# Mamba-2 mixer of a hybrid decoder layer: 512-token convolution tiles, packed decay rows, finished rows turned behind the next state products

## The diff under test

- Tiles of the convolution are one block of 128 channels by 512 tokens; there are again 48. Fifteen run ahead of the first chunk, three in each of the chunks 0 to 10. The tanh and the last VectorE operation of a tile are one instruction over 512 columns in place of two over 256.
- The decay rows: two copies of a 51-row packing (3 parts of 16 heads and three rows of log decays) stand at partitions 0 and 64; a chunk's rows come by 2 DMAs from a copy in DRAM, into one of two buffers. The mask products of a group of quarters run first, then the decay products, even quarters on rows 0 to 50, odd ones on rows 64 to 114.
- turn_x of the next chunk moves ahead of states, turn_m of the last one behind states.
- On VectorE dt_x and decay_x (the scaling by dt and by the decay) move up behind add_state, scaled moves to the end of the chunk. The weights are formed in place (L), so the exponentials of the next chunk wait for ydiag.
- On GpSimd the third tile's head and tail copies move ahead of rstd. The raw rows' output moves one chunk up, so does the first load of the next phase's weights.

```diff
-            PR = [(S, j) for S in range(8) for j in range(6)]
+            PR = [(S, j) for S in range(4) for j in range(12)]
+            AHEAD = 15
             pn = {x: n for n, x in enumerate(PR)}
...
-                return 4 if ci < 16 else 2
+                return 4
...
-                k = 3 * (ci + 3) + n
+                k = AHEAD + 3 * ci + n
...
-                        sp.wait_ge(ac_lo, ci // 4)
-                        if ci:
-                            sp.wait_ge(seg_mm, ci - 1, seg_n(ci - 1) - 1)
-                        for h in range(16):
-                            src = acs[h:96:32, c.c0:c.c0 + c.R]
-                            dst = md[16 + h:96:32, h * 128:h * 128 + c.R]
-                            e.dma_start(out=dst, in_=src).then_inc(*md_in.up(ci, h))
+                        sp.wait_ge(acd_out, 2)
+                        if ci >= 2:
+                            sp.wait_ge(seg_mm, ci - 2, seg_n(ci - 2) - 1)
+                        for d in range(2):
+                            e.dma_start(out=c.md[48 + 64 * d:51 + 64 * d],
+                                        in_=acsd.rearrange("j (q d h) t -> j q d h t", q=2, d=2)[:, :, d, :, c.c0:c.c0 + c.R]).then_inc(*md_in[ci % 2].up(ci, d))
...
+                    sp.wait_ge(ac_lo, 4)
+                    for j in range(3):
+                        e.dma_start(out=acsd[j], in_=acs[32 * j:32 * j + 16, :]).then_inc(*acd_out.up(j))
+                    for d in range(2):
+                        for j in range(3):
+                            r0 = 64 * d + 16 * j
+                            e.dma_start(out=acs2[r0:r0 + 16, :], in_=acs[32 * j:32 * j + 16, :]).then_inc(*ac2_in.up(d, j))
+                        e.dma_start(out=acs2[64 * d + 48:64 * d + 51, :], in_=acs[16:96:32, :]).then_inc(*ac2_in.up(d, 3))
...
                     def conv_proj(S, j):
                         wait_bank(pe, "P", S, j)
-                        for b in range(2):
-                            blk = 2 * j + b
-                            for kc in range(8):
-                                i = e.matmul(bank("P", S, j)[:, b * 256:(b + 1) * 256], lhsT=wx[:, kc, blk * 128:(blk + 1) * 128],
-                                             rhs=hT[:, kc, S * 256:(S + 1) * 256], start=(kc == 0), stop=(kc == 7))
+                        for kc in range(8):
+                            i = e.matmul(bank("P", S, j)[:, :], lhsT=wx[:, kc, j * 128:(j + 1) * 128],
+                                         rhs=hT[:, kc, S * 512:(S + 1) * 512], start=(kc == 0), stop=(kc == 7))
...
-                        for b in range(2):
-                            for i_ in range(4):
-                                i = e.matmul(bank("Q", S, j)[:, b * 256:(b + 1) * 256], lhsT=diagW[:, 2 * j + b, i_, :], rhs=rawb[sl][:, b, i_:i_ + 256],
-                                             start=(i_ == 0), stop=(i_ == 3))
+                        for i_ in range(4):
+                            i = e.matmul(bank("Q", S, j)[:, :], lhsT=diagW[:, j, i_, :], rhs=rawb[sl][:, i_:i_ + 512],
+                                         start=(i_ == 0), stop=(i_ == 3))
...
                     def segs(ci, qs):
                         c = Chunk(ci)
-                        pe.wait_ge(md_in, ci, 15)
+                        pe.wait_ge(ac2_in, 1, 3)
+                        pe.wait_ge(md_in[ci % 2], ci, 1)
                         for q in qs:
-                            hs = slice(q * c.hq, (q + 1) * c.hq)
-                            out = bank("sg", ci, q)[c.rs, 0:512].rearrange("p (h l) -> p h l", h=c.hq)
+                            out = bank("sg", ci, q)[c.rs, 0:4 * c.R].rearrange("p (h l) -> p h l", h=4)
                             wait_bank(pe, "sg", ci, q)
-                            e.matmul(out, lhsT=c.acs, rhs=c.md[:, hs, :], start=True, stop=False)
-                            e.matmul(out, lhsT=idb[c.rs, c.rs], rhs=c.NEG.unsqueeze(1).to_broadcast([c.R, c.hq, c.R]),
+                            e.matmul(out, lhsT=idb[:, c.rs], rhs=c.NEG.unsqueeze(1).to_broadcast([128, 4, c.R]), start=True, stop=False)
+                        for q in qs:
+                            ks = slice(64 * (q % 2), 64 * (q % 2) + 51)
+                            e.matmul(bank("sg", ci, q)[c.rs, 0:4 * c.R].rearrange("p (h l) -> p h l", h=4), lhsT=c.acs[ks], rhs=c.md[ks, q // 2],
                                      start=False, stop=True).then_inc(*seg_mm.up(ci, q))
 
...
-                                    i = e.matmul(bank("yd", ci, g)[c.rs, (h % 8) * 64:(h % 8 + 1) * 64], lhsT=c.wT[:, h, :], rhs=xdtv[:, h, :], start=False, stop=(h % 2 == 1))
+                                    i = e.matmul(bank("yd", ci, g)[c.rs, (h % 8) * 64:(h % 8 + 1) * 64], lhsT=c.L[:, h, :], rhs=xdtv[:, h, :], start=False, stop=(h % 2 == 1))
...
-                    conv_mm(*PR[8])
+                    conv_mm(*PR[AHEAD - 1])
                     for ci in CH:
                         if pair_of(ci, 0):
                             conv_proj(*pair_of(ci, 0))
-                        if ci:
-                            turn_m(ci - 1)
                         ydiag(ci)
                         if ci == 16:
                             sample_out(15)
...
                         if 1 <= ci < 16:
                             sample_out(ci - 1)
                         if ci < 16:
+                            turn_x(ci + 1)
                             states(ci)
+                        if ci:
+                            turn_m(ci - 1)
                         if pair_of(ci, 1):
                             conv_proj(*pair_of(ci, 1))
-                        if 13 <= ci < 16:
-                            raw_rows(ci - 13)
+                        if 12 <= ci < 15:
+                            raw_rows(ci - 12)
                         if ci < 16:
-                            turn_x(ci + 1)
                             segs(ci + 1, range(2))
                         if pair_of(ci, 0):
                             conv_mm(*pair_of(ci, 0))
-                        if ci < 15:
+                        if ci < 16:
                             segs(ci + 1, range(2, 4))
                         if pair_of(ci, 2):
                             conv_proj(*pair_of(ci, 2))...
-                        e.copy(out=rawb[n % 2][:, :, 3:259], in_=bank("P", S, j)[:, :].rearrange("p (b t) -> p b t", b=2)).then_inc(*raw_set.up(S, j))
+                        e.copy(out=rawb[n % 2][:, 3:515], in_=bank("P", S, j)[:, :]).then_inc(*raw_set.up(S, j))
...
-                        for b in range(2):
-                            i = e.activation(out=thc[n % 2][:, b * 256:(b + 1) * 256], in_=bank("Q", S, j)[:, b * 256:(b + 1) * 256], func=AF.Tanh,
-                                             bias=cbh[:, 2 * j + b:2 * j + b + 1])
-                        i.then_inc(*cth.up(S, j))
+                        e.activation(out=thc[n % 2], in_=bank("Q", S, j)[:, :], func=AF.Tanh, bias=cbh[:, j:j + 1]).then_inc(*cth.up(S, j))
...
-                            act.wait_ge(wT_set, ci - 1, 1)
+                            act.wait_ge(ydiag_mm, ci - 1, 1)
...
-                            dve.wait_ge(yoff_mm, 2 * S - 3, 1)
-                        for b in range(2):
-                            blk = 2 * j + b
-                            i = e.scalar_tensor_tensor(out=xbcs[S % 2][:, blk, :], in0=bank("Q", S, j)[:, b * 256:(b + 1) * 256], scalar=cbh[:, blk:blk + 1],
-                                                       in1=thc[sl][:, b * 256:(b + 1) * 256], op0=ALU.add, op1=ALU.mult)
-                        i.then_inc(*xbc.up(S, j))
+                            dve.wait_ge(yoff_mm, 4 * S - 5, 1)
+                        elif S == 1:
+                            dve.wait_ge(ac2_in, 1, 3)
+                            dve.wait_ge(acd_out, 2)
+                            dve.wait_ge(scv_tr, 1)
+                        e.scalar_tensor_tensor(out=xbcs[S % 2][:, j, :], in0=bank("Q", S, j)[:, :], scalar=cbh[:, j:j + 1],
+                                               in1=thc[sl], op0=ALU.add, op1=ALU.mult).then_inc(*xbc.up(S, j))
...
+                    decay_x(0)
                     weights(0, range(2))
-                    decay_x(0)
-                    conv_out(*PR[8])
+                    conv_out(*PR[AHEAD - 1])
                     for ci in CH:
                         outputs(ci)
                         if ci < 16:
                             add_state(ci)
+                            dt_x(ci + 1)
+                        if ci < 15:
+                            decay_x(ci + 1)
                         gate(ci)
                         if ci < 16:
-                            dt_x(ci + 1)
                             weights(ci + 1, range(1))
                         if pair_of(ci, 0):
                             conv_out(*pair_of(ci, 0))
                         if ci < 16:
                             weights(ci + 1, range(1, 2))
-                            if ci < 15:
```

(116 more changed lines are left out.)

83 lines of the change are left out of this document (31 added, 52 removed).

## The computation

```python
def _causal_conv(xbc, prev, w, bias):          # 1536 channels, 4 taps
    xp = jnp.concatenate([prev, xbc], axis=1)
    y = xp[:, 0:L] * w[0] + ... + xp[:, 3:3 + L] * w[3]
    return jax.nn.silu(y + bias), xp[:, -3:]

# per chunk of 128 tokens, 16 heads of 64 channels, 2 groups, state 128
x = xf * dt[..., None]
a_cs = jnp.cumsum(dt * a, axis=-1)
cb = jnp.einsum("bclgn,bcsgn->bcgls", Cc, Bc)
wmat = cb[:, :, :, None] * _segsum_exp(a_cs)   # exp(a_cs[l] - a_cs[s]) for s <= l, else 0
y_diag = jnp.einsum("bcghls,bcsghp->bclghp", wmat, x)
decay = jnp.exp(a_cs[..., -1:] - a_cs)
st = jnp.einsum("bclgn,bcghl,bclghp->bcghpn", Bc, decay, x)
h = h * chunk_decay + st                       # from chunk to chunk
y_off = jnp.einsum("bclgn,bcghpn,bcghl->bclghp", Cc, h_in, jnp.exp(a_cs))
y = (y_diag + y_off + xh * d_skip) * silu(z)
y = y * rsqrt(mean over a group of y * y + EPS) * ssm_norm
```

## Baseline

| | |
|---|---|
| timed runs | 1476.35 us median of 3 (1476.35, 1303.64, 1485.35) |
| the profiled execution's own time | 1308.44 us |
| its span on the slowest core (core 1) | 1306.9 us; other cores 1286.7 to 1304.7 us |
| granted TensorE clock, mean of a core | 0.964 to 0.976 |
| PE busy | 1165.7 us (89%) |
| DVE busy | 663.9 us (51%) |
| ACT busy | 480.6 us (37%) |
| POOL busy | 426.1 us (33%) |
| convolution tiles: first P matmul to last | 189.6 to 444.7 us |

### Its profile

One profiled execution on the slowest core, in us unless ns is written; L12 is line 12 of the kernel. 1 busy time (PEld: TensorE's weight loads), 2 busy tenths in 40 slices (PEclk: granted clock), 3 DMA queues, 4 the chain that ended last, 5 costly groups with the idle time before them and its releaser, 6 DMA issues.

```text
span 1306.9 us, 24452 instructions; the slowest of 8 cores (1286.7 to 1306.9 us)
## 1 busy us (share of the span) xinstructions
PE 1165.7 (89%) x7864; PEld 633.3 (48%) x7864; DVE 663.9 (51%) x1198; ACT 480.6 (37%) x916; POOL 426.1 (33%) x603
## 2 busy tenths in 40 slices
PE   1799989788888756999999899999999999999985
PEld 0455547677666533444444344444444444444432
DVE  1476653788888844334343245523344435343366
ACT  2676545577666643211111143321111121212143
POOL 3205620244444322342332222223323232433342
PEclk9999987999999976999999999999999999999997
DMA  9890110122222361955843542253123030303023
GB/s 206 193 188 33 38 57 10 26 35 35 35 35 38 43 78 48 140 104 127 138 113 98 133 125 80 67 103 65 21 45 63 3 65 1 65 2 65 1 113 153
DMA packets 104289, 97.60 MB, mean 75 GB/s; under 512 B 27555, under 2 KB 86435, under 8 KB 104134
## 3 DMA queue, kind: packets, MB, share of 16 engines
q0 software_dynamic: 54480, 38.31, 22.0%
q1 hardware_dynamic: 49686, 57.73, 14.8%
HBM read 111.72 MB, written 24.43 MB: 104 GB/s over the span
## 4 chain that ended last, share of the span: by engine, by line
PE 53%; DMA 3%; issue 2%; DVE 1%; ACT 1%; POOL 0%; DVEq 0%; POOLq 0%; ACTq 0%; SPq 0%
PE bank L2046 17%; PE bank L2068 17%; PE bank L2028 4%; PE bank L1979 4%; PE bank L1987 4%; PE bank L1991 4%; PE bank L1983 2%; DMA arena<-sssm 2%; DMA arena<-xin 1%; DVE arena L2211 1%; PE bank L2000 1%; PE bank L2014 0%; DVE arena L2157 0%; ACT arena L2133 0%; ACT arena L2108 0%
## 5 line engine op out<-in xcount | busy, mean ns | idle before, releaser
L2211 DVE TENSOR_TENSOR arena<-arena,bank 128x512 f32<-128x512 f32 (+1 forms) x272 | 185.5, 687 | 272.0 <-PE bank L2068 270.4
L2046 PE MATMUL bank<-arena 128*128 128x512 bf16 (+1 forms) x1280 | 237.1, 342 | 12.2 <-ACT arena L2108 9.7
L2068 PE MATMUL bank<-arena 128*128 128x512 bf16 (+1 forms) x1088 | 245.6, 384 | 2.4 <-DVE arena L2211 2.4
L2244 POOL TENSOR_TENSOR arena<-arena 128x512 bf16<-128x512 bf16 (+1 forms) x160 | 141.5, 889 | 269.5 <-ACT arena L2108 269.4
L2108 ACT ACTIVATE arena<-bank 128x512 bf16<-128x512 f32 (+1 forms) x160 | 83.2, 522 | 329.5 <-PE bank L2046 322.5
L2046 PEld LDWEIGHTS bank<-arena 128*128 128x128 bf16 x1280 | 108.7, 98 | 136.5 <-issue 17.8
L2068 PEld LDWEIGHTS bank<-arena 128*128 128x128 bf16 (+1 forms) x1088 | 107.3, 99 | 132.4 <-issue 11.9
L1184 PE MATMUL bank<-arena 128*128 128x256 bf16 x768 | 94.8, 279 | 7.7 <-DVE arena L1587 6.1
L2259 POOL TENSOR_TENSOR arena<-arena 128x512 bf16<-128x512 f32 (+1 forms) x40 | 42.9, 1077 | 147.0 <-DVE arena L2148 123.8
L1184 PEld LDWEIGHTS bank<-arena 128*128 128x128 bf16 x768 | 75.4, 100 | 26.4 <-issue 13.5
L2028 PE MATMUL bank<-arena 128*128 128x512 bf16 (+1 forms) x272 | 64.1, 392 | 5.8 <-DVE arena L2182 5.1
(11 more groups left out here) (224 smaller groups left out, 1690.8 us busy)
## 6 DMA issues: line engine op xcount, KB each, us to landing
arena<-xin SPq DMA_DIRECT2D x32, 512.0 KB, 6.9
arena<-sssm SPq DMA_DIRECT2D x16, 512.0 KB, 5.4
nss<-arena SPq DMA_DIRECT2D x16, 512.0 KB, 3.5
arena<-w_up POOLq DMA_DIRECT2D x8, 1024.0 KB, 9.5
arena<-w_down POOLq DMA_DIRECT2D x8, 1024.0 KB, 13.6
yout<-arena SPq DMA_DIRECT2D x16, 512.0 KB, 2.6
gzd<-arena SPq DMA_DIRECT2D x16, 256.0 KB, 2.2
arena<-sssm POOLq DMA_DIRECT2D x16, 256.0 KB, 5.8
```

The costliest lines, as they stand in the source:

```text
L2046: i = e.matmul(banks[6 + f % 2][:, 0:n], lhsT=wup[p % 2][:, kc, f * 128:(f + 1) * 128], rhs=hT[:, kc, c0:c0 + n], start=(kc == 0), stop=(k ...
L2068: i = e.matmul(banks[down_bank[m]][0:rows, :], lhsT=upT[k % 2][:, f, j0:j0 + rows], rhs=wdn[p % 2][:, f, half * 512:(half + 1) * 512], sta ...
L2211: e.tensor_tensor(out=x1[0:rows, t, hs], in0=x1[0:rows, t, hs], in1=banks[down_bank[m]][0:rows, :], op=ALU.add).then_inc(*x1_add.up(p, t, ...
L2244: e.tensor_tensor(out=upT[k % 2][:, f, 0:n], in0=rl[f % 2][:, 0:n], in1=rl[f % 2][:, 0:n], op=ALU.mult).then_inc(*up_set.up(k, f))
```

## A guess before measuring

Chunks with tiles were taken as bound by waits between TensorE and VectorE, no single engine. 266 us becomes 18 + 11 x 14.7 + 5 x 14.1 = 250; 16 and some 5 us saved give 1285 us, 8 in 10 between 1268 and 1301.

## On the chip

The edit cost 2.0% of the run time.

The changed kernel takes 1331.8 us (median of 4 runs, 1327.8 to 1334.0) against 1303.6 and 1306.9 us for the kernel before: a ratio of 1.020, 95% interval 1.015 to 1.025. It is slower, by 1.5 to 2.5%.

What follows compares the result with a forecast made beforehand.

Steps and rivals of the forecast that it cites:

- No engine sets the pace in chunks with tiles; waits in program order take the rest: Chunks with convolution tiles: of 30 us TensorE busy 26.31, VectorE 26.02; the rest lost to waits between them.
- The change removes two stalls of TensorE, 1.12 us for a head copy on GpSimd and 0.50 us for a bank; net 1.2 us of the 15.9 per chunk: Chunks with tiles: both stalls go, but VectorE is nearly as full, so 1.2 us per chunk, 13 us over 11 chunks.
- the 15.9: Time of one chunk with tiles before the change, 436.44 - 420.57 us, used for chunks 0 to 12.
- The 14.7: Forecast time in us of each of 11 chunks with tiles after the change.
- The clock: In the last chunks: emptier chunks lower TensorE's granted clock, part of the 1312 us counter-case; no separate size given.
- Chunks without tiles fall from 19.6 to 14.1 us, as the wait for the decay rows' DMAs ends and turning finished rows later hides 1.5 us of scaling: Chunks 11 to 15: a 4.03 us DMA wait ends and an estimated 1.5 us more is hidden, giving 14.1 us each.
- the later turning: Chunks without tiles: turning finished rows later hides part of VectorE's scaling, an estimated 1.5 us per chunk.
- Six more tiles ahead of chunk 0 cost 18 us: Before chunk 0: six added tiles at 2.95 us of TensorE each, 18 us more.
- Some 5 us more are saved in the sample chunk and its neighbours: Sample chunk and its neighbours: the same two waits stand there, so some 5 us more go.
- The strongest way to the other side: an uneven start, in-place weights and a lower clock in the last chunks, 1312 us: Uneven early tiles, exponentials waiting for ydiag, lower clock: 18 us added against 12 saved; 0.07 for slower overall.

## Looking back

### Why the prediction was wrong

The main cause of the measured slowdown is one move: turn_x of the next chunk, the turning of its rows and the product of its B and C rows, runs ahead of the state products on TensorE. With that move alone undone (turn_x late, in the program and in the ring of banks) the kernel took 1289.0 us (one run; the kernel before took 1305.1 beside it) in place of 1331.8, and its ten middle chunks 140.8 us in place of 171.2. With the places of VectorE's two scalings put back as well it took 1291.9 us.

The prediction was 1285 us with a range of 1268 to 1301 us; the time was 1331.8. Its steps:

- *No engine sets the pace in chunks with tiles; waits in program order take the rest.* Right. Before, VectorE was busy for 131.8 and TensorE for 136.7 of 155.5 us there.
- *The change removes two stalls of TensorE, 1.12 us for a head copy on GpSimd and 0.50 us for a bank; net 1.2 us of the 15.9 per chunk.* This step failed. The two stalls went, but the step priced only what the new order takes away and put at nothing what it adds: it did not walk the ring of banks. With turn_x's two products ahead of them, the second state product and turn_m take the banks of ydiag, which VectorE freed 1.9 and 3.3 us after yoff's end (334.6 and 336.0 against 332.7 us in one such chunk), and the 1.9 us projection that used to cover this time now comes behind them. TensorE waited 1.0 and 1.1 us there in each chunk, and 0.7 us later for the bank of turn_x's second product, which ScalarE frees: 16.3 us per chunk at full clock, not 14.7. What the step did price was about right: with turn_x late the chunk took 14.1 us, and with the whole order of before, where the two stalls are back, 15.4, so 1.3 us less against the forecast 1.2. The 14.7 itself came out too high because the 15.9 was read from a single chunk; the ten chunks of the kernel before took 15.5 each. The whole new order put into the kernel before, with nothing else, cost it 1.8% (1.2 to 2.5%).
- *The clock* came into the forecast only for the emptier last chunks. In the middle ones it fell from 2.4 to 1.2 GHz behind the two waits, in three or six of the ten chunks, depending on the core: a chunk of the same 113 matmuls took 17.9 us at a mean granted clock of 0.90 and 16.3 at 1.00. Of the 15.7 us that the ten chunks lost on the profiled core, some 9 are this, as an estimate: six chunks, about 1.5 us each. The kernels with turn_x late kept 1.00 in all ten. The Trainium skill, TensorE: Matmul & The Clock Gate, section "A second HAM failure mode: psum-queue depth-cycling", tells of another kernel in which short pauses between groups of products, made by cycling through PSUM banks, keep the clock going down and up. By that page, these traces agree: the pauses of 1.0 and 1.1 us are waits for banks, and behind them the clock fell and rose again.
- *Chunks without tiles fall from 19.6 to 14.1 us, as the wait for the decay rows' DMAs ends and turning finished rows later hides 1.5 us of scaling.* Right in kind, by the sum. The four steps from chunk 11 to 15 took 62.2 us in place of 71.1, and 57.6 with turn_x late, 14.4 per chunk. With the order of before and the new decay rows they took 58.1, so the later turning gave 0.5 us in four chunks and not 1.5 in each. No TensorE wait for a DMA is left there; the decay rows weren't changed by themselves.
- *Six more tiles ahead of chunk 0 cost 18 us.* Somewhat too much: chunk 1 came 14.0 us later.
- *Some 5 us more are saved in the sample chunk and its neighbours.* Not seen: from chunk 15 to the end the profiled core took 817.8 us against 815.2, and the eight cores 808 to 819 against 807 to 815.
- *The strongest way to the other side: an uneven start, in-place weights and a lower clock in the last chunks, 1312 us.* None of the three made the slowdown. With tiles, in-place weights and early tiles kept and only the order put back, the kernel took 1308.7 us, 0.4% over before, though its last chunks did run at a lower granted clock than before (0.74 against 0.85).

What stays open: turn_x's place in the program and its place in the ring were always moved together. That the waits are for banks is read from the trace and borne out by one run, in which the second tile's projection was put ahead of the state products: there TensorE's longest wait went to the mask product that takes turn_x's bank (1.4 us a chunk), as the ring says. A kernel with turn_x early and other banks wasn't tried. Part of why the banks come free late is VectorE's own order: it was at the norm's scaling until 333.2 us, half a microsecond past yoff's end, and only then began on yoff and ydiag. That scaling was not put back with turn_x left early. What makes the clock fall in one chunk and not in the next isn't settled either: the kernel with the order of before waited 2.3 us a chunk in all, more than the 2.1 of the two waits here, and kept 1.00.

### What to carry to other kernels

Where PSUM is a ring, moving one product moves the bank of every product behind it. Before such a move, write down for each product whose bank it takes and when the reader of that bank is done, and look at what TensorE has to do between a group and the first reuse of its banks. Here 1.9 us of projection in that place, in the changed kernel, cut the two waits from 2.1 to 0.7 us a chunk, but made a new one of 1.4 further on; in the fastest kernel the projection itself waited 1.0 us for ydiag's first bank and so covered the wait for the second. A dependency that the data doesn't have is in the ring all the same, and a list of removed stalls does not show it.

### What the runs showed of the hardware

Products on two halves of the array ran side by side, and gained almost nothing. The changed kernel's two decay products have 51 rows each, on rows 0 to 50 and 64 to 114, and write two banks. Both together took 0.39 us, where one full product of 512 columns took 0.38, but they began 0.52 us after the first of two mask products, and the next product came 0.33 us behind their start:

```profile
341.00 0.60 PE L1225 MATMUL bank<-arena 128*128 128x512 bf16 x2
...
341.52 0.39 PE L1228 MATMUL bank<-arena 51*128 51x512 bf16 x2
...
341.85 1.90 PE L1204 MATMUL bank<-arena 128*128 128x512 bf16 x8
```

From the first mask product to the next work it is 0.85 us. In the kernel before, four products one after the other, of 96 and 128 rows, for the same two quarters took 425.16 - 424.28 = 0.88:

```profile
424.28 0.38 PE L1206 MATMUL bank<-arena 96*128 96x512 bf16 x1
...
425.16 1.04 PE L1195 MATMUL bank<-arena 128*128 128x256 bf16 x8
```

Where the time goes shows on the queue of weight loads, here in the kernel with turn_x alone put back: it idles 0.43 us before the pair's loads, which start only with the pair itself at 336.55, and 0.23 us before the next. In the kernel before, the weights of a mask product were loaded at 424.28 and used at 424.50, while the product ahead ran. Why the pair's loads start late isn't shown.

```profile
336.55 0.10 PEld L1228 LDWEIGHTS bank<-arena 51*128 51x128 bf16 x2 [0.43 <-issue]
336.87 0.55 PEld L1214 LDWEIGHTS bank<-arena 128*128 128x128 bf16 x4 [0.23 <-issue]
```

The Trainium skill, TensorEngine Tiling (Array Packing), section "Overview", gives up to 2x for products of at most 64 rows. The pair itself agrees (0.39 us for two); with the late start and the late next product around it, nearly all of it was given back (0.85 us against 0.88).

Half as many matmuls of twice the width brought TensorE's work no gain that shows: eight products of 512 columns took 1.89 us at full clock, sixteen of 256 had taken 1.91 in the kernel before.
